# Reordering VectorE and ScalarE work at mixer steps, group boundaries and the end of an encoder-trunk kernel

**Trace summary.** One profiled execution on the slowest core, in us unless ns is written; L12 is line 12 of the kernel. 1 busy time (PEld: TensorE's weight loads), 2 busy tenths in 40 slices (PEclk: granted clock), 3 DMA queues, 4 the chain that ended last, 5 costly groups with the idle time before them and its releaser, 6 DMA issues.

```text
span 1814.4 us, 20901 instructions
## 1 busy us (share of the span) xinstructions
PE 1762.7 (97%) x8118; PEld 1465.8 (81%) x8118; DVE 1128.0 (62%) x1178; ACT 762.0 (42%) x1186; POOL 143.2 (8%) x139
## 2 busy tenths in 40 slices
PE   7999999889999999999999999999999999999996
PEld 7888777777888888888888888888888878888885
DVE  5678787876545665764566647545566575545446
ACT  5556444464353334444433343443333543333232
POOL 3000111000001110000011200000112000000001
PEclk9999999999999999999999999999999999999998
DMA  7597666667866666667666666776665657666654
GB/s 260 214 348 283 234 237 234 242 258 266 312 236 223 224 224 213 242 241 292 221 223 223 224 222 220 264 282 222 222 221 210 240 185 278 239 225 236 240 199 161
DMA packets 80902, 432.67 MB, mean 238 GB/s; under 512 B 8860, under 2 KB 10780, under 8 KB 42916
## 3 DMA queue, kind: packets, MB, share of 16 engines
q1 hardware_dynamic: 57764, 347.44, 51.7%
q10 hardware_dynamic: 23040, 83.90, 13.4%
HBM read 360.00 MB, written 71.30 MB: 238 GB/s over the span
## 4 chain that ended last, share of the span: by engine, by line
PE 84%; DVE 8%; ACT 3%; DMA 2%; issue 2%; POOL 0%; ACTq 0%; SPq 0%; POOLq 0%; DVEq 0%
PE up_ps L1129 14%; PE up_ps L1131 14%; PE up_ps L1130 14%; PE ring_ps L1148 12%; PE ring_ps L1150 12%; PE ring_ps L1149 12%; DVE m_acc L811 2%; DVE w_slot L744 1%; DMA wd_raw<-w_down 1%; DVE a_slot L752 1%; DVE wu_lo L735 1%; PE ring_ps L1173 1%; ACT wu_hi L491 1%; ACT dt_hi L597 1%; PE ring_ps L1175 1%
## 5 line engine op out<-in xcount | busy, mean ns | idle before, releaser
L735 DVE TENSOR_TENSOR wu_lo<-wu_raw,wu_hi 128x1024 fp32r<-128x1024 f32 x158 | 201.6, 1276 | 587.4 <-ACT wu_hi L491 587.3
L1129 PE MATMUL up_ps<-h_hi,wu_hi 128*128 128x512 f32 x1280 | 501.6, 392 | 5.3 <-DVE wu_lo L735 4.5
L1130 PE MATMUL up_ps<-h_lo,wu_hi 128*128 128x512 f32 x1280 | 499.2, 390 | 0.0
L1131 PE MATMUL up_ps<-h_hi,wu_lo 128*128 128x512 f32 x1280 | 499.0, 390 | 0.0
L528 ACT ACTIVATE a_raw<-up_ps 128x512 f32<-128x512 f32 x160 | 95.3, 596 | 530.6 <-PE up_ps L1131 530.6
L811 DVE TENSOR_TENSOR m_acc<-ring_ps,m_acc 128x1024 f32<-128x1024 f32 x245 | 298.6, 1219 | 26.7 <-PE ring_ps L1150 26.1
L1148 PE MATMUL ring_ps<-w_slot,a_slot 128*128 128x512 f32 x760 | 298.7, 393 | 3.9 <-DVE a_slot L752 3.9
L1150 PE MATMUL ring_ps<-w_slot,a_slot 128*128 128x512 f32 x760 | 296.8, 391 | 0.0
L1149 PE MATMUL ring_ps<-w_slot,a_slot 128*128 128x512 f32 x760 | 296.7, 390 | 0.0
L1129 PEld LDWEIGHTS up_ps<-h_hi,wu_hi 128*128 128x128 f32 x1280 | 241.1, 188 | 56.5 <-DVE wu_lo L735 6.2
L1131 PEld LDWEIGHTS up_ps<-h_hi,wu_lo 128*128 128x128 f32 x1280 | 240.8, 188 | 50.5
(11 more groups left out here) (136 smaller groups left out, 1626.9 us busy)
## 6 DMA issues: line engine op xcount, KB each, us to landing
w_slot<-w_cache SPq DMA_DIRECT2D x134, 1024.0 KB, 5.1
w_more<-w_cache SPq DMA_DIRECT2D x90, 1024.0 KB, 5.0
wu_raw<-w_up ACTq DMA_DIRECT2D x160, 512.0 KB, 3.3
w_cache<-w_slot SPq DMA_DIRECT2D x56, 1024.0 KB, 4.9
wd_raw<-w_down SPq DMA_DIRECT2D x16, 1024.0 KB, 9.6
xr<-x SPq DMA_DIRECT2D x20, 512.0 KB, 7.5
out<-m_acc SPq DMA_DIRECT2D x20, 512.0 KB, 4.9
pw_slot<-pw_cache SPq DMA_DIRECT2D x16, 512.0 KB, 4.4
```

The source lines that it names most:

```text
L735: nc.vector.tensor_tensor(wu_lo[:, u % FT, :, :], wu_raw[:, u % FT, :, :], wu_hi[:, u % FT, :, :].bitcast(f32), ALU.subtract).then_inc(wu_ ...
L1129: nc.tensor.matmul(o, hi, h2_hi[:, d, :], start=(d == 0), stop=False)
L1130: nc.tensor.matmul(o, hi, h2_lo[:, d, :], start=False, stop=False)
L1131: last = nc.tensor.matmul(o, lo, h2_hi[:, d, :], start=False, stop=(d == DT - 1))
```

**Timings so far.**

| | before |
|---|---|
| device time, median of 3 runs | 1815.93 us (1815.53 to 1818.11) |
| the profiled execution: time, span | 1816.2 us, 1814.4 us |
| TensorE matmuls busy | 1762.7 us, 97% |
| VectorE busy | 1128.0 us, 62% |
| ScalarE busy | 762.0 us, 42% |
| GpSimd busy | 143.2 us, 8% |
| mean granted TensorE clock | 0.99 |
| chain that ended last | PE 84%, DVE 8%, ACT 3%, DMA 2%, issue 2% |

**Task.**

```python
def trunk(x):                                   # once for x_prompt, once for x_sample
    h = rms_norm(x, norm_mix_g)
    x = x + pool_mixer(h, pool_w, pool_scale)   # per 256 channels: centred mean over 2, 4, 8 or 16
                                                # tokens minus h, times a 256x256 matrix
    h = rms_norm(x, norm_mlp_g)
    a = relu(h @ w_up)                          # 1024 -> 4096
    x = x + (a * a) @ w_down                    # 4096 -> 1024
    return rms_norm(x, final_norm_g)
```

**Change tried.**

- In the steps that mix a window, TensorE's transposes of the window go ahead of the step's first up tile, and ScalarE copies them ahead of that tile's activation.
- In every step VectorE evicts P7 ahead of the weight sum for P5 and the weight split for the next P1.
- In the step before a boundary VectorE's sum for P6, its weight split and the weight sum for P4 leave the step's tail; the boundary does them, the first two behind the first two h2 tiles.
- At boundaries the order of h2 splits, evictions, activation splits and weight splits changes on both engines, and the seven combining adds are issued one by one (`combine`) instead of in two blocks of five and two. Two of the final norm's four statistics move behind the third up tile's activation.
- At the end the combining adds are spread too, with the last activation split ahead of the fourth of them, and the rows are finished in the order 0, 1, 2, 3.

```diff
--- before.py
+++ after.py
@@ -61,13 +61,17 @@
 WARM_UP = (20, 18)
 FIRST = 0
 FIRST_OUTS = WINDOWS * TT
-END_ORDER = (2, 3, 0, 1)
 
 STATS_STEP = 2
 WINDOW_STEP = 3
 MIXED_STEP = 7
 
 SUM_STEPS = [sum(v + 2 for v in range(w)) for w in range(WINDOWS + 1)]
+
+
+def end_order(g):
+
+    return (0, 1, 2, 3) if g == LAST else (2, 3, 0, 1)
 
 
 def is_boundary(n):
@@ -401,7 +405,7 @@
                              pw_cache[w]).then_inc(pw_slot_in, 16)
 
             def store(g):
-                for i, j in enumerate(END_ORDER):
+                for i, j in enumerate(end_order(g)):
                     sp.wait_ge(final_done, TT * g + i + 1)
                     sp.dma_start(out[g, j * P:(j + 1) * P, :].rearrange("p (h e) -> p h e", h=NH),
                                  out_rows(j)).then_inc(out_moved, 16)
@@ -585,13 +589,16 @@
                 nc.scalar.activation(h2_hi[:, d, :], h2_bank(m, d), ACT.Copy,
                                      scale=g_mlp_c[:, d:d + 1]).then_inc(h2_hi_done, 1)
 
-            def final_stats(g):
-                q0 = NP * (PAIRS * (g + 1) - 1)
+            def final_stats(g, r):
+
                 squares = dt_hi[:, :, :]
-                for i, j in enumerate(END_ORDER):
+                if r == 0:
+                    act.wait_ge(combined, NP * g + 4)
+                    act.wait_ge(ring_read, TURN[NP * (PAIRS * (g + 1) - 1) + P2] + 1)
+                else:
                     act.wait_ge(combined, NP * (g + 1))
-                    if j < 2:
-                        act.wait_ge(ring_read, TURN[q0 + P2] + 1)
+                for j in (2 * r, 2 * r + 1):
+                    i = end_order(g).index(j)
                     if i > 0:
                         act.wait_ge(ms_f_done, TT * g + i)
                     nc.scalar.activation(squares, out_rows(j), ACT.Square, scale=D ** -0.5,
@@ -659,10 +666,10 @@
                 g, s = n // PAIRS, n % PAIRS
                 mixes, w = g < LAST, s - WINDOW_STEP
                 windows = mixes and 0 <= w < WINDOWS
+                if windows:
+                    keep_turned(g + 1, w)
                 activate(4 * n)
                 split_wu(4 * n + 2)
-                if windows:
-                    keep_turned(g + 1, w)
                 split_a(q0 + 2)
                 split_w(q0 + 3)
                 split_a(q0 + 3)
@@ -699,23 +706,35 @@
             def boundary(n):
                 q0 = NP * (n - 1)
                 g = n // PAIRS
-                for k in range(4):
-                    split_h2(g, 2 * k)
-                    split_h2(g, 2 * k + 1)
-                    split_a(q0 + 2 + k)
-                    split_w(q0 + 3 + k)
+                split_h2(g, 0)
+                split_h2(g, 1)
+                split_a(q0 + P6)
+                split_h2(g, 2)
+                split_h2(g, 3)
+                split_w(q0 + P3)
+                split_h2(g, 4)
+                split_h2(g, 5)
+                split_a(q0 + P3)
+                split_w(q0 + P4)
+                split_a(q0 + P4)
+                split_h2(g, 6)
+                split_h2(g, 7)
+                split_w(q0 + P7)
+                split_a(q0 + P7)
+                split_w(q0 + P2)
                 activate(4 * n)
                 split_wu(4 * n + 2)
-                split_a(q0 + 6)
+                split_a(q0 + P2)
                 activate(4 * n + 1)
                 split_wu(4 * n + 3)
-                split_a(q0 + 7)
-                final_stats(g - 1)
+                split_a(q0 + NP + P1)
+                final_stats(g - 1, 1)
                 activate(4 * n + 2)
                 split_wu(4 * n + 4)
+                final_stats(g - 1, 0)
                 activate(4 * n + 3)
                 split_wu(4 * n + 5)
-                split_a(q0 + 8)
+                split_a(q0 + NP + P5)
 
             for n in range(STEPS):
                 if is_boundary(n):
@@ -724,7 +743,8 @@
                     step(n)
             for k in range(2, NP):
                 split_a(NP * (STEPS - 1) + k)
-            final_stats(LAST)
+            final_stats(LAST, 0)
+            final_stats(LAST, 1)
 
         @block.vector
         def _(dve):
@@ -803,7 +823,7 @@
                 if s == 0 and g > 0 and k == P3:
                     dve.wait_ge(out_moved, 16 * TT * g)
                 if s == PAIRS - 1 and k in (P7, P2):
-                    dve.wait_ge(combined, NP * g + {P2: 3, P7: 5}[k])
+                    dve.wait_ge(combined, NP * g + {P2: 1, P7: 5}[k])
                 dve.wait_ge(ring_full, r + 1)
                 if s == 1 and k == P4:
                     dve.wait_ge(p4_begun, g + 1)
@@ -819,24 +839,31 @@
                     rest = {P3: x_quad(0, 1), P7: x_quad(1, 1), P2: x_quad(0, 0)}[k]
                     nc.vector.tensor_tensor(dst, src, rest, ALU.add).then_inc(ring_read, 1)
 
-            def combine_first(g):
+            def combine(g, i):
 
                 q0 = NP * (PAIRS * (g + 1) - 1)
-                p5, p6, p1, p2, p3, p7 = (product_sum(k) for k in (P5, P6, P1, P2, P3, P7))
-                dve.wait_ge(ring_read, TURN[q0 + P3] + 1)
-                nc.vector.tensor_tensor(p6, p6, p1, ALU.add).then_inc(combined, 1)
-                nc.vector.tensor_tensor(p3, p3, p5, ALU.add).then_inc(combined, 1)
-                nc.vector.tensor_tensor(p2, p2, p1, ALU.add).then_inc(combined, 1)
-                dve.wait_ge(combined, NP * g + 2)
-                nc.vector.tensor_tensor(p3, p3, p6, ALU.add).then_inc(combined, 1)
-                nc.vector.tensor_tensor(p7, p7, p6, ALU.add).then_inc(combined, 1)
-
-            def combine_rest(g):
-                q0 = NP * (PAIRS * (g + 1) - 1)
-                p5, p4, p7 = (product_sum(k) for k in (P5, P4, P7))
-                dve.wait_ge(ring_read, TURN[q0 + P7] + 1)
-                nc.vector.tensor_tensor(p4, p7, p4, ALU.subtract).then_inc(combined, 1)
-                nc.vector.tensor_tensor(p7, p7, p5, ALU.add).then_inc(combined, 1)
+                p1, p2, p3, p4, p5, p6, p7 = (product_sum(k) for k in (P1, P2, P3, P4, P5, P6, P7))
+                if i == 1:
+                    dve.wait_ge(ring_read, TURN[q0 + P1] + 1)
+                    nc.vector.tensor_tensor(p2, p2, p1, ALU.add).then_inc(combined, 1)
+                elif i == 2:
+                    dve.wait_ge(ring_read, TURN[q0 + P6] + 1)
+                    nc.vector.tensor_tensor(p6, p6, p1, ALU.add).then_inc(combined, 1)
+                elif i == 3:
+                    dve.wait_ge(ring_read, TURN[q0 + P3] + 1)
+                    nc.vector.tensor_tensor(p3, p3, p5, ALU.add).then_inc(combined, 1)
+                elif i == 4:
+                    dve.wait_ge(combined, NP * g + 3)
+                    nc.vector.tensor_tensor(p3, p3, p6, ALU.add).then_inc(combined, 1)
+                elif i == 5:
+                    dve.wait_ge(combined, NP * g + 2)
+                    nc.vector.tensor_tensor(p7, p7, p6, ALU.add).then_inc(combined, 1)
+                elif i == 6:
+                    dve.wait_ge(ring_read, TURN[q0 + P7] + 1)
+                    nc.vector.tensor_tensor(p4, p7, p4, ALU.subtract).then_inc(combined, 1)
+                elif i == 7:
+                    dve.wait_ge(combined, NP * g + 6)
+                    nc.vector.tensor_tensor(p7, p7, p5, ALU.add).then_inc(combined, 1)
 
             def add_pooled(m, w):
                 c = slice(w * WC, (w + 1) * WC)
@@ -965,10 +992,9 @@
                 if n > 0:
                     evict(q0 + P4)
                     split_a(q0 + P2)
+                    evict(q0 + P7)
                 sum_w(n, P5)
                 split_w(q0 + NP + P1)
-                if n > 0:
-                    evict(q0 + P7)
                 split_a(q0 + NP + P1)
                 if windows:
                     add_pooled(g + 1, w)
@@ -980,43 +1006,50 @@
                 if n > 0:
                     evict(q0 + P2)
                 split_a(q0 + NP + P5)
-                sum_a(n, P6)
-                split_w(q0 + NP + P6)
-                sum_w(n, P4)
+                if not is_boundary(n + 1):
+                    sum_a(n, P6)
+                    split_w(q0 + NP + P6)
+                    sum_w(n, P4)
 
             def boundary(n):
                 q0 = NP * (n - 1)
                 g = n // PAIRS
                 split_h2(g, 0)
                 split_h2(g, 1)
+                sum_a(n - 1, P6)
+                split_w(q0 + P6)
                 evict(q0 + P1)
+                split_h2(g, 2)
+                split_h2(g, 3)
                 split_a(q0 + P6)
                 sum_a(n - 1, P3)
+                sum_w(n - 1, P4)
                 split_w(q0 + P3)
-                split_h2(g, 2)
-                split_h2(g, 3)
                 evict(q0 + P5)
-                split_a(q0 + P3)
-                sum_a(n - 1, P7)
-                split_w(q0 + P4)
                 split_h2(g, 4)
                 split_h2(g, 5)
+                split_a(q0 + P3)
                 evict(q0 + P6)
+                split_w(q0 + P4)
```

(26 more changed lines are left out.)

**Forecast.** TensorE, busy for 97% of the span, was taken as the bound, so only its waits could be won: 9 + 4.5 + 1.5 + 1 = 16, less 1 for new small waits, 15 us, so 1801.0 us, range 1796 to 1808.

**After the run.** Change in run time: -1.2%.

| | before | after |
|---|---|---|
| device time, median | 1816.18 us | 1795.63 us |
| ratio, 95% interval | | 0.9884 (0.9867 to 0.9901) |
| span of the profiled execution | 1814.4 us | 1793.4 us |
| TensorE busy | 1762.7 us | 1756.7 us |
| VectorE busy | 1128.0 us | 1123.0 us |

The change made the kernel 20.5 us faster, a little more than the range allowed for. TensorE's busy time fell by 6 us although it has the same 8118 matmuls: some of them ran at a higher clock.

A forecast was written before the change was run, and what follows sets the result against it.

The forecast's parts named there:

- What a wait costs: TensorE over the whole span: each wait removed comes off the end almost whole, at its own length.
- the term for P7: First group's four window steps: evicting P7 first brings it 2.3 us forward in each, about 9 us.
- What makes the next step's up weights late: Up weights: spread combining adds save perhaps 1.5 of TensorE's 4.5 us of waits.
- Which waits the earlier eviction removes: First group's pooling products: of 12.7 us in six waits for evictions, about 9 go and 3 to 4 stay.
- The transposes ahead of the up tile: Window steps on TensorE: the transposes only change places, 0 us.
- new small waits: No place named: 1 us taken off the sum of the gains.
- The boundaries' h2 waits: Boundaries: three VectorE operations go behind the first h2 pairs, 3 us at the first, about 0.5 at three others, 4.5 in all.
- The end: Last product: its activation split goes ahead of the combines, about 2 us back, the norm's chain keeps one: 1 us.
- The way to the slower side: VectorE, held at P7's eviction, brings next weights 2.4 us late in seven steps, 17 us: 1820 us; chance of slower 0.03.

**Why the gain was larger than forecast.**

The forecast was 1801 us, 15 us less than before; the change took 1795.6 us, 20.5 us less. The main cause of the outcome is what the forecast named: TensorE, busy for 97% of the span, was waiting on VectorE's and ScalarE's order, and each wait removed came off the end. That only waiting could be won was not so: TensorE's busy time fell too, by 6.0 us (1762.7 to 1756.7), as less of it ran at half clock. In the traces TensorE's waits for evictions, h2, up weights and the last activation split went from 31.1 us to 11.8, with one new wait of 1.7 us. The size was off: three terms were too small, one cost was left out, and the rest came near.

- **What a wait costs (too small).** The forecast took a wait at its own length. In the window steps of the first group each wait of over 2 us for the eviction of product P7 or P4 was followed by a stretch at 1.2 instead of 2.4 GHz, and a step was longer by 1.4 to 1.8 us on top of its waits. With P7's eviction alone moved forward, the waits fell by 7.9 us but the four steps by 12.4. That the rest is the clock was shown by giving TensorE idle transposes to do in these waits: with no eviction any earlier, the half-clock stretches went and three of the four steps were 1.4 to 1.5 us shorter, and the kernel 3.4 us faster. So the term for P7 came to 11.6 us instead of 9. The Trainium skill, "TensorE: Matmul & The Clock Gate", section "HAM oscillation — how this bites in real kernels", counts half of the throttled time as lost; the trace agrees: half clock from 185.4 to 188.9 us would lose 1.7 us by that, and the surplus of that step was 1.6.
- **What makes the next step's up weights late (wrong engine).** The forecast put TensorE's four waits of 1.1 us down to the blocks of combining adds on VectorE, hoped for 1.5 us from spreading them, and had no term for moving two of ScalarE's statistics. VectorE stood idle for 5.9 us ahead of those weights. The cause was ScalarE's block of four row statistics, which held up their high part: with the block cut in two and the adds left as they were, all four waits went, 5.3 us. The adds hold ScalarE only until the last of them, and spreading them did not bring that one earlier (22.9 us into the boundary step before, 23.0 after). This is the largest missed term, 3.8 us.
- **Which waits the earlier eviction removes (half right).** The forecast brought P7's eviction forward by 2.3 us in four steps, for 9 us, with 3 to 4 us left. What went is exactly the waits of the second half of the pooling products, for P7: 2.40, 2.23, 2.24 and 1.01 us. The first half waits for P4's eviction, and with P7's eviction alone moved its 1.31 and 3.53 us stayed to the digit. So 7.9 us of waits went, not 9, and the clock more than made up for it.
- **The transposes ahead of the up tile (not free).** The forecast had them at 0, and 1 us aside for new small waits anywhere. With them put back in place, the changed kernel's steps 1 to 6 took 269.4 instead of 271.6 us: they cost 2.2 us, of which 1.66 is the wait of the first window's transposes for ScalarE's normed rows. That is a low figure, as half clock in the fourth window cost 0.8 us more in the kernel with the transposes put back.
- **The boundaries' h2 waits (right, slightly small).** Moving three of VectorE's operations behind the first h2 tiles was forecast at 4.5 us, 3 at the first boundary and 0.5 at each later one. The boundary's order alone gave 5.6: 2.6 at the first and 1.0 at each later one.
- **The end (right in size, by luck).** Forecast 1 us, of 2 that TensorE wins and 1 that the norm's chain keeps; the last step and the end took 0.7 us less. TensorE won more: its last matmul ended 65.5 us into that stretch before and 61.8 after. The last product began 2.4 us earlier, its wait down from 3.9 to 1.1 us, and took 1.4 us less, as it no longer ran in part at half clock. The chain behind it, through eviction, adds, statistics and norm, grew by almost as much, from 11.5 to 14.5 us. Which of the edits to the end made it longer was not run alone.
- **The way to the slower side did not occur.** The forecast allowed that VectorE, held at P7's eviction, would bring the next weights late. With P7 evicted first, steps 1 and 2 took 40.8 us each as before, and the first two window steps ran at 45.1 to 45.2 us without any wait, so the weights it pushes back were never late.

The parts add up: 11.6 us for P7's eviction (12.4 in the windows, less 0.8 at the first boundary), 5.6 for the boundary order, 5.3 for the statistics and 0.7 at the end, less 2.2 for the transposes, are 21.0; the start, which varies by itself, took 0.7 back: 20.3, against 21.0 between the two spans. These are single traces of each kernel, and how long half clock lasted differs from trace to trace, so the fit to a microsecond is in part luck. The spreading of the combining adds at the boundaries, and the reordering behind the last step, were not run alone.

**What to carry to other kernels.**

When a wait of the engine that bounds the kernel is named after VectorE, look whether VectorE was itself idle: here the true cause stood one engine further back, in ScalarE's order. Then ask the same of that engine: ScalarE's own idle time ended with VectorE's last add. Price a wait of a busy TensorE by the step that it stands in, against the same step without a wait, and look at the granted clock there: 2.4 us of waiting cost 4.0. And a piece of work moved forward on the bounding engine needs its inputs forward too: the transposes cost time because the rows they read came no earlier.

**What the runs showed of the hardware.**

In the first group's steps ahead of the boundary a wait of 2.2 us was mostly, not always, followed by half clock: behind waits of 2.40, 2.23 and 2.24 us it was, and the shorter ones of 1.31, 1.66 and 1.74 us had none; but in the kernel with the statistics in halves 0.27 and 2.26 us in the first window had none either. Such a stretch mostly cost 1.4 to 1.6 us, once 2.4, where half clock went on for 5.4 us behind the wait.

The same stands at the first boundary. Before, TensorE ran at half clock from the end of its wait of 5.52 us, at 396.3, to 400.5 us; in the change, behind 2.83 us, from 386.3 to 389.7; and with the window's transposes put back, behind 2.68 us, not at all. So part of the 4.0 us won in steps 7 and 8 is the clock too, and whether a wait of this length brings half clock varied between kernels.

VectorE slowed while GpSimd formed the pooling sums, in the fourth window most (VectorE, before; GpSimd's sums ran from 308.9 to 320.1 us):

```profile
307.95 1.22 DVE L811 TENSOR_TENSOR m_acc<-ring_ps,m_acc 128x1024 f32<-128x1024 f32 x1
309.09 2.35 DVE L752 TENSOR_TENSOR a_slot<-s_sum,a_slot 128x512 fp32r<-128x512 f32 x1
...
313.70 2.94 DVE L744 TENSOR_TENSOR w_slot<-t_sum,w_slot 128x1024 fp32r<-128x1024 f32 x1
316.56 3.42 DVE L735 TENSOR_TENSOR wu_lo<-wu_raw,wu_hi 128x1024 fp32r<-128x1024 f32 x1
319.91 1.21 DVE L811 TENSOR_TENSOR m_acc<-ring_ps,m_acc 128x1024 f32<-128x1024 f32 x1
```

Operations with both inputs in SBUF took 2.35 us instead of 0.68, and 2.94 and 3.42 instead of 1.22. The Trainium skill, "SBUF — State Buffer", section "Terms", has VectorE and GpSimd share one port pair, which one of them holds for a full instruction while the other blocks; these rows agree with it. It fits that the waits for P4's eviction stand only in the third and fourth windows, where GpSimd's sums are longest (7.5 and 10.8 us busy, against 2.5 and 4.7). No run took these sums away, so that link is argued, not shown.
